# Differential attention with its scores made twice: once with queries on partitions for the row maxima, once with keys on partitions for the weights

## The chip, the cores and the metric

The kernel runs on one core of a Trainium2 chip. The metric is the device time of one execution in microseconds (us), the median over executions. One core has five engines that run their own instruction streams and meet at semaphores: PE (TensorE, matrix products and transposes), DVE (VectorE), ACT (ScalarE), POOL (GpSimd) and SP (SyncE, which here issues the DMAs). Products are accumulated in eight PSUM banks of 128 partitions x 512 f32.

## The reference

One layer with 2048 rows (queries and keys) of width 1024. A normed input is projected into three groups of heads: stick-breaking attention (8 heads), differential attention (4 heads) and cross-attention into 256 memory tokens (4 heads). The gated results are joined, multiplied by the output weights, normed and added to the input. The change concerns the differential heads: each has two maps m of scores, of 32 dimensions, and one value matrix of 64 columns.

```
sc = einsum('bqhmd,bkhmd->bhmqk', qb, k) * scale
allowed = key_chunk[None, :] <= q_chunk[:, None]        # chunks of 64 rows
p = softmax(where(allowed, sc, -inf), axis=-1)
a = p[:, :, 0] - lam * p[:, :, 1]
o = einsum('bhqk,bkhe->bqhe', a, v)
y_df = rmsnorm(o, g_subln) * (1 - lambda_init) * silu(gate)
```

## The kernel before

The stages follow one another in the span: norm, value and gate projections (to about 372 us), stick-breaking attention (to 1195), memory cross-attention with the query and key projections of the differential heads beside it (to 1491), differential attention (to about 1904), and the output projection (16 blocks of 128 rows, each 48 products of 128x512 and 8 transposes).

Differential attention runs in 32 slots (`N_SL`). A slot is one head and two blocks of 128 queries, a big and a small one, which together see 17 blocks of keys. Its scores come in six units (`df_units`): PE multiplies with the queries as weights (L801) and adds a mask to the block on the diagonal (L804), so queries lie on partitions and keys along the free axis. The scores are negated, so the row maximum is a minimum: DVE takes it from PSUM (`df_min`, L1499, and L1503 where a row has two units), ACT makes the exponentials with that minimum as bias and their sums in the same instruction (`df_exp`, L1143). A unit of up to 1024 keys takes two PSUM banks, and three such pairs of banks rotate. DVE works out the reciprocals and the weight of the second map (`df_stats`), ACT scales that map (`df_weigh`, L1152), POOL subtracts it from the first (L1665). PE then transposes the 17 blocks of weights (`df_turn`, L827) into bank 6, ACT and DVE copy them to SBUF in turns (L1162, L1529), and PE multiplies with the values as weights (`df_values`, L843: 64 x 128 results). The result is turned back (L853) and normed. The queues are written out by hand: in a slot the six score units of slot s stand between the transposes and values of slot s-2.

Around it: the last step of cross-attention writes its result rows into one of two buffers (`acc`, L1476), whose store to DRAM (`y_scr`, L459) must land before the buffer is used again; SP issues the load of the differential queries and keys (`load_qk`) among those stores. POOL clears padding rows of the query and key tiles (L1655). At the end, PE waits for the last normed batch, then for the gated rows (`yb`, L1595), before the first transposes (L880) and products (L892 to L894) of the output stage.

Of the kernel before, what the change touches and what calls it, by code (L numbers as in the profile page):

```python
# [38 lines left out]
P = 128  # L39
# [50 lines left out]
N_SL = DF_H * SB // 2  # L90
UNITS = 6
GROUPS = (4, 4, 3, 3, 3)
GROUP_AT = tuple(sum(GROUPS[:g]) for g in range(len(GROUPS)))
N_GR = len(GROUPS)
PAIR = (SB + 1) * P
KEYS = 8 * P


def df_pair(s):
    k = s % (SB // 2)  # L100
    return s // (SB // 2), SB - 1 - k, k


def df_units(s):

    h, big, small = df_pair(s)
    return ([(big, first, first, keys, m) for m in range(2) for first, keys in ((0, KEYS), (KEYS, (big + 1) * P - KEYS))]
            + [(small, (big + 1) * P, 0, (small + 1) * P, m) for m in range(2)])


def df_blocks(s, g):

    h, big, small = df_pair(s)
    every = [(0, big, kb) for kb in range(big + 1)] + [(1, small, kb) for kb in range(small + 1)]
    return every[GROUP_AT[g]:GROUP_AT[g] + GROUPS[g]]


EVAC_ACT = (0, 2, 4)


def evacs(G, on_act):

    return sum((g % N_GR in EVAC_ACT) == on_act for g in range(G))


OUT_ROWS = [row for k in range(SB // 2) for row in (SB - 1 - k, k)]
WO_SLOT = {5 + 3 * k: k for k in range(DC)}
def build(nc, x, mem, positions, w_wide, w_narrow, w_out, g_pre, g_post, g_mem, g_subln,
          df_lambda, const_sq, const_col, out):
    ctx = ExitStack()  # L130
    with ctx:
# [27 lines left out]
        with ExitStack() as a:  # L159

            p2 = sb("p2", [P, 2, PAIR], F32, a)
            at = sb("at", [P, 3, TQ], F32, a)
            osb = sb("osb", [P, 2, 4, HD], F32, a)
            osq = sb("osq", [P, 4, HD], F32, a)
            ots = sb("ots", [HD, TQ], F32, a)
# [41 lines left out]
        with ExitStack() as last:  # L207
            wo_hi = sb("wo_hi", [P, DC, D], F32R, last)
            wo_lo = sb("wo_lo", [P, DC, D], F32R, last)
            with ExitStack() as a:  # L210

                df_qk = [[sb(f"df_{n}{u}", [P, 2, S], F32R, a) for n in ("q", "k")] for u in range(2)]
                df_q, df_k = ([df_qk[u][n] for u in range(2)] for n in range(2))
                p1 = sb("p1", [P, 3, PAIR], F32, a)
                v2 = sb("v2", [P, SB, HD], F32, a)
            yb = sb("yb", [P, 4, D], F32, last)
            gb = sb("gb", [P, 4, D], F32, last)
# [3 lines left out]
            ob = sb("ob", [P, 2, D], F32, last)  # L221
            gpost_b = sb("gpost_b", [P, D], F32, last)
# [96 lines left out]
        def _(sp):  # L319
# [181 lines left out]
            for k in range(2):  # L501
                load_wo(k)
# [1222 lines left out]
```

## Time and profile before

| what | value |
|---|---|
| median of 3 executions | 2110.27 us (2102.15 to 2114.96) |
| the profiled execution, its own time | 2109.54 us |
| its span (first to last instruction) | 2107.7 us |
| mean granted clock of PE | 0.928 of full |
| busy PE / DVE / ACT / POOL | 1895.4 / 1346.4 / 1087.5 / 557.1 us |
| busy, differential stage 1520 to 1901: PE / DVE / ACT / POOL | 330.53 / 307.25 / 296.91 / 165.37 us |

The 1.8 us between span and time lie around the program. Busy time of PE is counted from modelled ends of pipelined products, so the starts of successive products say more about what one costs than its duration. A granted clock of 1 is 2.4 GHz and 0.5 is 1.2 GHz; a value between them is the mean over a stretch that had both.

### The profile page before, as it was taken

The numbers are of one execution on the slowest core, as the hardware profiler recorded it, in microseconds if no ns is written. First come the engines' busy times: TensorE is split into PE (matmuls) and PEld (weight loads), VectorE is DVE, ScalarE is ACT, GpSimd is POOL, SyncE is SP. The second block draws the span as 40 slices with busy tenths as digits, with TensorE's granted clock in tenths as the row PEclk, the third lists the DMA queues.
The fourth block names the chain that finished last, engine by engine and source line by source line (L and its number), as shares of the span: only waits on it lengthen the run. The fifth ranks groups of instructions, "written<-read, shape, count | busy, mean of one in ns | idle before, by whom it ended". The sixth has DMA issues, their size and how long they took to land.

```text
span 2107.7 us, 34253 instructions
## 1 busy us (share of the span) xinstructions
PE 1895.4 (90%) x11552; PEld 1604.3 (76%) x11552; DVE 1346.4 (64%) x2805; ACT 1087.5 (52%) x2406; POOL 557.1 (26%) x438
## 2 busy tenths in 40 slices
PE   6999998899999999999999689998688889888998
PEld 6999997777877777777777577776466656667886
DVE  7606886576767676767676724444578888864544
ACT  6421111566666665656665523343477878872221
POOL 0000000344444443434343400102143444440000
PEclk9999998899999898989898869998689999989999
DMA  6322132001010101010100112425502122024542
GB/s 219 100 65 65 65 104 70 6 7 25 5 25 5 25 5 25 5 25 6 25 12 19 46 60 63 144 81 139 115 6 70 38 60 54 6 85 156 191 148 80
DMA packets 121867, 129.29 MB, mean 61 GB/s; under 512 B 81936, under 2 KB 94992, under 8 KB 120464
## 3 DMA queue, kind: packets, MB, share of 16 engines
q1 hardware_dynamic: 121744, 127.86, 20.9%
q8 instruction: 52, 0.85, 0.2%
q14 instruction: 71, 0.58, 0.1%
HBM read 85.89 MB, written 41.94 MB: 61 GB/s over the span
## 4 chain that ended last, share of the span: by engine, by line
PE 68%; DVE 15%; ACT 8%; issue 7%; DMA 2%; POOL 1%; SPq 0%; DVEq 0%; ACTq 0%; POOLq 0%
PE ps L658 6%; PE ps L612 6%; PE ps L613 5%; PE ps L614 5%; PE ps L644 4%; PE ps L599 4%; PE ps L601 4%; PE ps L600 4%; DVE small L1499 4%; PE ps L843 3%; PE ps L892 3%; PE ps L893 3%; PE ps L894 3%; PE ps L632 3%; PE ps L801 2%
## 5 line engine op out<-in xcount | busy, mean ns | idle before, releaser
L1639 POOL TENSOR_TENSOR ring_r<-ring,sp_hi 128x512 fp32r<-128x512 f32 (+1 forms) x320 | 358.8, 1121 | 833.2 <-DVE sp_hi L1362 833.2
L658 PEld LDWEIGHTS ps<-v,ring 128*128 128x128 f32 x2176 | 303.8, 202 | 37.3 <-issue 13.3
L658 PE MATMUL ps<-v,ring 128*128 128x65 f32 x2176 | 299.8, 280 | 4.9 <-ACT ring L1017 3.3
L1005 ACT ACTIVATE ring<-ps 128x512 f32<-128x512 f32 (+1 forms) x320 | 170.3, 532 | 250.2 <-PE ps L633 188.9
L1665 POOL TENSOR_TENSOR p<-p 128x1024 f32<-128x1024 f32 (+4 forms) x96 | 170.5, 1788 | 258.4 <-ACT p L1152 258.4
L612 PE MATMUL ps<-ht_hi,w_hl 128*128 128x512 f32 x448 | 202.5, 452 | 15.6 <-DVE sb_s L1389 7.9
L599 PE MATMUL ps<-w_hl,ht_hi 128*128 128x256 f32 x768 | 213.5, 278 | 0.7 <-DVE w_hl L1240 0.6
L600 PE MATMUL ps<-w_hl,ht_hi 128*128 128x256 f32 x768 | 213.3, 278 | 0.0
L601 PE MATMUL ps<-w_hl,ht_lo 128*128 128x256 f32 x768 | 213.2, 278 | 0.0
L1359 DVE SCALAR_TENSOR_TENSOR ring<-ring,ps 128x512 f32<-128x512 f32 (+1 forms) x320 | 191.7, 599 | 29.1 <-ACT ring L1010 28.1
L1376 DVE SCALAR_TENSOR_TENSOR acc<-ps,acc 128x256 f32<-128x256 f32 (+3 forms) x288 | 108.6, 377 | 138.7 <-PE ps L658 131.0
L1143 ACT ACTIVATE p<-ps,small 128x1024 f32<-128x1024 f32 (+4 forms) x192 | 164.2, 861 | 56.9 <-DVE small L1503 51.2
L1017 ACT ACTIVATE ring<-ps 128x512 f32<-128x512 f32 (+1 forms) x320 | 170.1, 532 | 39.9 <-PE ps L644 36.8
L1499 DVE TENSOR_REDUCE small<-ps 128x1 f32<-128x1024 f32 (+4 forms) x192 | 168.9, 906 | 31.5 <-PE ps L804 21.0
L613 PE MATMUL ps<-ht_lo,w_hl 128*128 128x512 f32 x448 | 183.6, 410 | 0.0
L614 PE MATMUL ps<-ht_hi,w_hl 128*128 128x512 f32 x448 | 182.3, 407 | 0.0
L1010 ACT ACTIVATE ring<-ring 128x512 f32<-128x512 f32 (+1 forms) x320 | 180.6, 564 | 1.6
L843 PE MATMUL ps<-at,v 128*64 128x128 f32 x1088 | 163.1, 293 | 0.0
L632 PE MATMUL ps<-sb_ma,sb_s 128*128 128x512 f32 (+1 forms) x320 | 139.9, 437 | 24.0 <-DVE sb_s L1389 21.5
L644 PE MATMUL ps<-sp_hi,negtri 128*128 128x512 f32 (+1 forms) x320 | 133.7, 418 | 30.7 <-POOL ring_r L1639 30.7
L801 PE MATMUL ps<-df_k,df_q 128*128 128x512 f32 (+3 forms) x320 | 117.5, 454 | 36.1 <-ACT p L1143 35.0
L600 PEld LDWEIGHTS ps<-w_hl,ht_hi 128*128 128x128 f32 x768 | 145.3, 189 | 0.0
(185 smaller groups left out, 4010.6 us busy)
## 6 DMA issues: line engine op xcount, KB each, us to landing
w_raw<-in_w_narrow SPq DMA_DIRECT2D x18, 512.0 KB, 4.1
xb<-in_x SPq DMA_DIRECT2D x16, 512.0 KB, 3.9
gate_scr<-ring SPq DMA_DIRECT2D x64, 128.0 KB, 1.8
qk_scr<-w_hl SPq DMA_DIRECT2D x32, 256.0 KB, 3.4
gb<-gate_scr SPq DMA_DIRECT2D x16, 512.0 KB, 3.7
yb<-y_scr SPq DMA_DIRECT2D x16, 512.0 KB, 4.7
xr<-in_x SPq DMA_DIRECT2D x16, 512.0 KB, 4.2
out_y<-ob SPq DMA_DIRECT2D x16, 512.0 KB, 2.9
```

The source lines that it names most:

```text
L599: pe.matmul(dst, ht_hi[:, dc, s:s + P], w_hi(WIDE, dc), start=(dc == 0), stop=False)
L600: pe.matmul(dst, ht_hi[:, dc, s:s + P], w_lo(WIDE, dc), start=False, stop=False)
L601: mm = pe.matmul(dst, ht_lo[:, dc, s:s + P], w_hi(WIDE, dc), start=False, stop=(dc == DC - 1))
L612: pe.matmul(ps[:, bank, :], w_hi(NARROW, dc), ht_hi[:, dc, cols], start=(dc == 0), stop=False)
L613: pe.matmul(ps[:, bank, :], w_hi(NARROW, dc), ht_lo[:, dc, cols], start=False, stop=False)
L614: mm = pe.matmul(ps[:, bank, :], w_lo(NARROW, dc), ht_hi[:, dc, cols], start=False, stop=(dc == DC - 1))
L632: pe.matmul(z, sb_s[:, kb * P:(kb + 1) * P], sb_ma[:, cols], start=True, stop=False)
L644: mm = pe.matmul(ps[:, Z_BANK[i % 5], j0 * P:TQ], negtri[:], part[:, i % 4, j0 * P:TQ], start=False, stop=True, skip_group_check=True)
L658: mm = pe.matmul(ps[:, 4 + i % 2, j * (HD + 1):(j + 1) * (HD + 1)], ring[:, 4 + i % 2, j * P:(j + 1) * P], v1[:, kb, :], start=True, stop= ...
L843: mm = pe.matmul(ps[0:HD, 7, o0:o0 + P], v, at[:, G % 3, n * P:(n + 1) * P], start=(kb == 0), stop=(kb == row))
L1499: least = nc.vector.tensor_reduce(df_stat(s, (0, 2, 0, 2, 6, 6)[j] + m), df_ps(j)[:, 0:keys], AXX, ALU.min)
L1639: nc.gpsimd.tensor_tensor(ring_r[:, i % 4, j0 * P:], ring[:, i % 4, j0 * P:], sp_hi[:, i % 4, j0 * P:].bitcast(F32), ALU.subtract).then_in ...
```

## The change

Differential attention is made in 32 passes (`DF_PASS`): a head, a group of four query blocks (512 queries, t = 0 to 3), and a map m. A pass has 4t+4 steps, one for each block of 128 keys, 320 in all (`DF_STEPS`).

- Row scores: 320 products with queries on partitions (`df_rows`, banks 0 to 2, 512 keys or fewer), 128 of them with a mask. DVE takes the minimum of each (`df_least`), then the least of a row's minima, splits it into a high and a low part and PE puts both on two rows of 512 (`df_maxima`, bank 5). ACT copies them into padding rows 96 and 97 of the query tile; the same padding rows of the key tile hold -1.
- Scores again: 320 products with keys on partitions (`df_scores`, banks 3 and 4), 128 masked. The padding rows subtract the minimum within the product. ACT makes the exponentials straight into `pt` (`df_exp`, three buffers), which is the left side that the values need: no transposes, copies, `df_weigh` or POOL difference of weights.
- Values: `pt` is now the weights of PE and v the moving side (1088 products of 65 columns, f32 as before). The 65th column is one, so it gives the sums. DVE scales by their reciprocals (`df_take`); POOL subtracts the two maps' results (128x256) and squares them.
- `df_schedule` sets how far row scores run ahead of the steps: two in most of the first slots, then one for each step, at most 21 ahead, and none in the last 20.
- Cross-attention has four result buffers in place of two. All four padding memsets stand on POOL ahead of the differential stage, and two are repeated when a query tile is used again. The subtraction for the low part of the output weights moves from DVE (L1591) to POOL.
- The output stage takes rows in natural order; its first loads, gating, transposes and splits are issued within the last slots of attention, and the store of the last attention batch after the second block has begun.

```diff
+DF_PASS = [(h, t, m) for h in range(DF_H) for t in range(NT) for m in range(2)]
+DF_STEPS = [(p, kb, max(0, kb - 4 * t)) for p, (h, t, m) in enumerate(DF_PASS) for kb in range(4 * t + 4)]
+N_DS = len(DF_STEPS)
+DF_FIRST = [DF_STEPS.index((p, 0, 0)) for p in range(len(DF_PASS))] + [N_DS]
+DF_HEAD = N_DS // DF_H
+DF_ROWS = [(p, j, c) for p, (h, t, m) in enumerate(DF_PASS) for j in range(4) for c in range(t + 1)]
...
+    first = -8
+    need = {s: max([0] + [DF_FIRST[p + 1] for p in range(len(DF_PASS)) if DF_FIRST[p] - 5 <= s]) for s in range(first, N_DS)}
+    for s in range(N_DS - 2, first - 1, -1):
+        need[s] = max(need[s], need[s + 1] - 2)
+    need[first - 1] = 0
+    for s in range(first, N_DS):
+        need[s] = max(need[s], min(need[s - 1] + (1 + s % 2 if s >= 0 else 0), s + 21, N_DS))
+    return need
+DF_UNTIL = df_schedule()
+DF_START = min(s for s in DF_UNTIL if DF_UNTIL[s]) - 1
+M_SLOT = {p: min(s for s in DF_UNTIL if DF_UNTIL[s] >= DF_FIRST[p + 1]) + 3 for p in range(len(DF_PASS))}
...
+OUT_ROWS = list(range(SB))
...
+        def m_rows(k):
+            return acc[:, k % 2, k // 2 % 2 * 2:k // 2 % 2 * 2 + 2, :]
...
+                if s == DF_FIRST[-8] + 28:
+                    sp.dma_start(gpost_b[:], g_post.broadcast_to((P, D))).then_inc(gpost_in, 16)
+                    for i in range(4):
+                        load_y(i)
+                    sp.wait_ge(df_z, DF_FIRST[-9])
+                    for u in range(2):
+                        load_xr(u)
...
+                if i == 1:
+                    store_batch(N_B - 1)
...
-            def df_turn(s, g):
...
-                    mm = pe.transpose(ps[:, 6, n * P:(n + 1) * P], p1[:, s % 3, (first + n) * P:(first + n + 1) * P], ident[:])
...
-                    mm = pe.matmul(ps[0:HD, 7, o0:o0 + P], v, at[:, G % 3, n * P:(n + 1) * P], start=(kb == 0), stop=(kb == row))
...
+            def df_rows(n):
...
+                if n >= 3:
+                    pe.wait_ge(df_mn, n - 2)
+                w = TQ if c < t else (j + 1) * P
+                mm = pe.matmul(ps[:, n % 3, 0:w], df_q[u][:, m, row * P:(row + 1) * P], df_k[u][:, m, c * TQ:c * TQ + w],
+                               start=True, stop=True)
+                if c == t:
+                    mm = pe.matmul(ps[:, n % 3, w - P:w], ident_b[:], df_mask_qk[:], start=False, stop=True,
+                                   skip_group_check=True)
+                mm.then_inc(df_n, 1)
+            def df_maxima(p):
+                pe.wait_ge(df_hl, p + 1)
+                if p:
+                    pe.wait_ge(df_m, p)
+                for j in range(4):
+                    mm = pe.matmul(ps[0:2, 5, j * P:(j + 1) * P], mhl[:, p % 2, j, :].bitcast(F32), ident[:], start=True, stop=True)
+                mm.then_inc(df_mt, 1)
+            def df_scores(s):
...
+                if kb == 0:
+                    pe.wait_ge(df_m, p + 1)
+                if s >= 2:
+                    pe.wait_ge(df_e, s - 1)
+                mm = pe.matmul(ps[:, 3 + s % 2, j0 * P:TQ], df_k[u][:, m, kb * P:(kb + 1) * P],
+                               df_q[u][:, m, t * TQ + j0 * P:(t + 1) * TQ], start=True, stop=True)
+                if kb >= 4 * t:
+                    mm = pe.matmul(ps[:, 3 + s % 2, j0 * P:(j0 + 1) * P], df_mask_qk[:], ident_b[:], start=False, stop=True,
+                                   skip_group_check=True)
+            def df_values(s):
...
+                if kb == 0 and p >= 2:
+                    pe.wait_ge(df_a, p - 1)
+                pe.wait_ge(df_e, s + 1)
+                v = v2 if h % 2 else v1
+                for j in range(j0, 4):
+                    mm = pe.matmul(df_out(m)[:, j, :], pt[:, s % 3, j * P:(j + 1) * P], v[:, kb, :],
+                                   start=(kb == 0 and j == 0), stop=(kb == 4 * t + j), skip_group_check=True)
...
+            for s in range(DF_START, N_DS + 2):
+                for n in range(DF_UNTIL.get(s - 1, N_DS), DF_UNTIL.get(s, N_DS)):
+                    df_rows(n)
+                for p in M_AT[s]:
+                    df_maxima(p)
+                if 0 <= s < N_DS:
+                    df_scores(s)
+                if 2 <= s:
+                    df_values(s - 2)
+                if s == N_DS - 8:
+                    pe.wait_ge(df_mn, N_DS)
+                    out_transposes(0)
+            pe.wait_ge(df_e, N_DS)
...
-            def df_exp(s, j):
...
-                nc.scalar.activation(dst, df_ps(j)[:, 0:keys], ACT.Exp, bias=bias, scale=-1.0, accum_out=total).then_inc(df_e, 1)
-            def df_weigh(s, part):
...
+            def df_maxima(p):
+                act.wait_ge(df_mt, p + 1)
+                nc.scalar.activation(df_q[h % 2][3 * DQ:3 * DQ + 2, m, t * TQ:(t + 1) * TQ], ps[0:2, 5, :], ACT.Copy).then_inc(df_m, 1)
+            def df_exp(s):
+                j0 = DF_STEPS[s][2]
+                if s >= 3:
+                    act.wait_ge(df_o, s - 2)
+                act.wait_ge(df_z, s + 1)
+                nc.scalar.activation(pt[:, s % 3, j0 * P:], ps[:, 3 + s % 2, j0 * P:], ACT.Exp, scale=-1.0).then_inc(df_e, 1)
...
-                    if k >= 2:
-                        dve.wait_ge(m_yout[k % 2], 16 * (k // 2))
+                    if k >= 4:
+                        dve.wait_ge(m_yout[k % 4], 16 * (k // 4))
...
+            def df_least(n):
...
+                nc.vector.tensor_reduce(mins[:, p % 2, j, c:c + 1], ps[:, n % 3, 0:w], AXX, ALU.min).then_inc(df_mn, 1)
...
+                    nc.vector.tensor_reduce(least, mins[:, p % 2, :, 0:t + 1], AXX, ALU.min).then_inc(df_ml, 1)
...
+                    nc.vector.tensor_copy(mhl[:, p % 2, :, 0], least).then_inc(df_mh, 1)
...
+                    nc.vector.tensor_tensor(mhl[:, p % 2, :, 1], least, mhl[:, p % 2, :, 0].bitcast(F32), ALU.subtract).then_inc(df_hl, 1)
+            def df_take(p):
+                b, m = divmod(p, 2)
+                rc = df_col(b, 4 * m)
+                dve.wait_ge(df_o, DF_FIRST[p + 1])
+                if b >= 2:
+                    dve.wait_ge(df_y, b - 1)
+                nc.vector.reciprocal(rc, df_out(m)[:, :, HD]).then_inc(df_rc, 1)
+                dve.wait_ge(df_rc, p + 1)
+                if m:
+                    nc.vector.tensor_scalar(df_col(b, 8), rc, lam, None, ALU.mult).then_inc(df_kap, 1)
+                    dve.wait_ge(df_kap, b + 1)
+                    rc = df_col(b, 8)
+                if b >= 2:
+                    dve.wait_ge(df_yok, b - 1)
+                nc.vector.tensor_tensor((ot2 if m else osb)[:, b % 2], df_out(m)[:, :, 0:HD],
+                                        rc.unsqueeze(2).broadcast_to((P, 4, HD)), ALU.mult).then_inc(df_a, 1)
...
+            def df_norm(b):
+                dve.wait_ge(df_y0, b + 1)
+                newton(df_col(b, 16), df_col(b, 24), df_col(b, 28), df_col(b, 32), df_nr, 4 * b)
...
+            for s in range(DF_START, N_DS + 3):
+                for n in range(DF_UNTIL.get(s - 1, N_DS), DF_UNTIL.get(s, N_DS)):
+                    df_least(n)
+                for p in EVAC_AT[s - 3]:
+                    df_take(p)
+                for b in BATCH_AT[s - 7]:
+                    df_variance(b)
+                for b in BATCH_AT[s - 11]:
+                    df_norm(b)
+                if s in (N_DS - 24, N_DS - 20, N_DS - 16):
+                    out_gate((s - N_DS + 24) // 4)
+                if s == N_DS - 5:
+                    out_lo(0)
...
-            for x in df_qk[0]:
-                nc.gpsimd.memset(x[3 * DQ:P, :, :].bitcast(F32), 0.0).then_inc(df_pad[0], 1)
-                    nc.gpsimd.tensor_tensor(a, a, p2[:, s % 2, first:end], ALU.subtract).then_inc(df_a, 1)
+            for u in range(2):
+                for dst, value in zip(df_qk[u], (0.0, -1.0)):
+                    nc.gpsimd.memset(dst[3 * DQ:P, :, :].bitcast(F32), value).then_inc(df_pad[u], 1)
...
+            def df_difference(b):
...
+                nc.gpsimd.tensor_tensor(y, y, ot2[:, b % 2], ALU.subtract).then_inc(df_y, 1)
...
+                nc.gpsimd.tensor_tensor(osq[:], y, y, ALU.mult).then_inc(df_sq, 1)
...
+                    nc.gpsimd.tensor_tensor(wo_lo[:, k, :], w_raw[:, (k % 2) * D:(k % 2 + 1) * D], wo_hi[:, k, :].bitcast(F32),
+                                            ALU.subtract).then_inc(wo_lo_ok, 1)
```

PE, in the middle of the stage before: scores (L801) of 512 keys or fewer with a mask (L804), transposes of weights p (L827), value products (L843).

```order
L801 MATMUL ps<-df_k,df_q 128x512 x3
L801 MATMUL ps<-df_k,df_q 128x384
L804 MATMUL ps<-df_mask_qk,ident_b 128x128
L827 MATMUL ps<-ident,p 128x128 x4
L843 MATMUL ps<-at,v 64x128 x3
L801 MATMUL ps<-df_k,df_q 128x512 x2
L827 MATMUL ps<-ident,p 128x128 x4
L843 MATMUL ps<-at,v 64x128 x4
```

PE, in the middle of the stage after: row scores L786 with mask L789, transposed scores L811 with mask L814, values L830.

```order
L811 MATMUL ps<-df_q,df_k 128x128
L814 MATMUL ps<-ident_b,df_mask_qk 128x128
L830 MATMUL ps<-v,pt 128x65 x3
L786 MATMUL ps<-df_k,df_q 128x384
L789 MATMUL ps<-df_mask_qk,ident_b 128x128
L811 MATMUL ps<-df_q,df_k 128x512
L830 MATMUL ps<-v,pt 128x65 x2
L786 MATMUL ps<-df_k,df_q 128x512
L811 MATMUL ps<-df_q,df_k 128x512
```

The transposes are gone; each step now has a row score, a score and a run of one to four value products.

PE, at the end of the stage after: the last scores and values, the output stage's transposes (L840) and its first products (L856 to L858).

```order
L811 MATMUL ps<-df_q,df_k 128x128
L814 MATMUL ps<-ident_b,df_mask_qk 128x128
L830 MATMUL ps<-v,pt 128x65 x6
L840 MATMUL ps<-ident,yb 128x128 x8
L856 MATMUL ps<-wo_hi,yt_hi 128x512
L857 MATMUL ps<-wo_lo,yt_hi 128x512
```

The first block's transposes stand eight steps earlier, so only the second block's lie between the last values and the first output product.

DVE, in the middle of the stage after: minima of row scores (L1420), least of a row (L1424), its split (L1428, L1430), then the taking of a pass's results (L1439, L1447).

```order
L1420 TENSOR_REDUCE mins<-ps 128x1 x4
L1424 TENSOR_REDUCE small<-mins 128x4
L1428 CAST mhl<-small 128x4
L1430 TENSOR_TENSOR mhl<-small,mhl 128x4
L1420 TENSOR_REDUCE mins<-ps 128x1 x2
L1439 RECIPROCAL small<-ps 128x4
L1447 TENSOR_TENSOR osb<-ps,small 128x256
```

No copy of transposed weights stands between the minima any more.

## Rows read from the trace of the kernel before

**Rows 1.** Windows by stage: us, then busy time of each engine, granted PE clock, DMA.

```profile
core 0: us, PE busy (x) PEld busy (x) DVE busy (x) ACT busy (x) POOL busy (x), PEclk, DMA share, GB/s
372.00:1195.00 823.00, 758.02 (x4308) 644.74 (x4306) 577.83 (x1374) 527.24 (x1117) 358.75 (x320) 0.93 0.06 14
...
1464.00:1491.00 27.00, 15.66 (x75) 14.37 (x76) 6.25 (x19) 6.62 (x21) 3.51 (x2) 0.50 0.68 142
1491.00:1520.00 29.00, 17.53 (x61) 11.10 (x61) 18.94 (x30) 16.33 (x33) 5.12 (x3) 0.55 0.73 166
1520.00:1901.00 381.00, 330.53 (x2078) 243.30 (x2077) 307.25 (x609) 296.91 (x612) 165.37 (x93) 0.93 0.18 44
...
1912.00:2107.00 195.00, 187.24 (x880) 155.97 (x880) 90.25 (x188) 43.19 (x126) 0.00 (x0) 0.99 0.43 154
1226.00:1250.00 24.00, 20.88 (x97) 20.75 (x98) 6.49 (x25) 7.02 (x27) 0.00 (x0) 0.52 0.15 44
```

**Rows 2.** Waits from 1520 to 1901: us in total, times, longest us.

```profile
ACT p L1143 <- DVE small L1503: 35.7, 22, 3.9
...
DVE at L1529 <- PE ps L827: 25.9, 28, 3.5
PE ps L801 <- ACT p L1143: 23.5, 17, 3.2
```

**Rows 3.** Groups by form, 1490 to 1904: busy us, mean ns, idle before.

```profile
L1499 DVE TENSOR_REDUCE small<-ps 128x1 f32<-128x512 f32 x16 | 10.9, 683 | 1.0 <-PE ps L804 0.9
L1143 ACT ACTIVATE p<-ps,small 128x512 f32<-128x512 f32 x16 | 10.9, 681 | 0.0
...
L1499 DVE TENSOR_REDUCE small<-ps 128x1 f32<-128x256 f32 x16 | 6.6, 415 | 1.7 <-PE ps L804 1.7
```

**Rows 4.** PE timeline in stick-breaking attention: start, duration, instruction.

```profile
804.56 0.39 PE L632 MATMUL ps<-sb_ma,sb_s 128*128 128x512 f32 x1
804.78 0.40 PE L633 MATMUL ps<-sb_mb,sb_s 128*128 128x512 f32 x1
805.02 0.23 PE L635 MATMUL ps<-sb_mask,ident_b 128*128 128x128 bf16 x1
805.06 0.48 PE L644 MATMUL ps<-sp_hi,negtri 128*128 128x512 f32 x1
805.38 0.40 PE L644 MATMUL ps<-ring_r,negtri 128*128 128x512 f32 x1
805.61 1.00 PE L658 MATMUL ps<-v,ring 128*128 128x65 f32 x8
806.42 0.42 PE L632 MATMUL ps<-sb_ma,sb_s 128*128 128x384 f32 x1
806.68 0.34 PE L633 MATMUL ps<-sb_mb,sb_s 128*128 128x384 f32 x1
```

**Rows 5.** Timeline, end of differential attention and start of the output stage.

```profile
1895.80 1.09 PE L843 MATMUL ps<-at,v 128*64 128x128 f32 x8
...
1900.07 1.52 PE L843 MATMUL ps<-at,v 128*64 128x128 f32 x12
...
1908.31 3.65 PE L880 MATMUL ps<-ident,yb 128*128 128x128 f32 x16 [5.57 <-DVE yb L1595]
...
1912.34 0.77 PE L892 MATMUL ps<-wo_hi,yt_hi 128*128 128x512 f32 x1 [0.39 <-DVE yt_lo L1601]
```

**Rows 6.** Timeline, last steps of cross-attention; idle before in brackets.

```profile
1461.38 2.68 DVE L1468 TENSOR_SCALAR small<-small 128x2 f32<-128x2 f32 x1
...
1468.11 22.91 SPq L459 DMA_DIRECT2D y_scr<-acc  x6
...
1481.52 0.17 DVE L1474 RECIPROCAL small<-small 128x2 f32<-128x2 f32 x1 [10.52 <-DMA y_scr<-acc]
...
1490.36 0.29 DVE L1476 TENSOR_TENSOR acc<-ps,small 128x128 f32<-128x128 f32 x1
```

**Rows 7.** Source view of one small DVE operation: minimum, median, longest ns.

```profile
L1551 DVE TENSOR_TENSOR small<-small x16: 161/2182/2346, 1560.0 to 1904.3; 128x4 f32<-128x4 f32 x16
```

More of the change, by code:

```diff
@@ L87 @@
 N_MT = (M_H // 2) * SB
[L90 to L108, printed above, removed]
@@ L128, in build @@
+WO_SLOT = {20 + 36 * k: k for k in range(DC)}
 def build(nc, x, mem, positions, w_wide, w_narrow, w_out, g_pre, g_post, g_mem, g_subln,
@@ L210, in build @@
             with ExitStack() as a:
[L212 to L217, printed above, removed]
+                df_even = [sb(f"df_{n}0", [P, 2, S], F32R, a) for n in ("q", "k")]
             yt_hi = sb("yt_hi", [P, 2, DC, P], F32R, last)
@@ L488, in load_y @@
             def load_y(i):
-                row, first = OUT_ROWS[i], (DF_H - 1) * SB // 4
+                row = OUT_ROWS[i]
+                b = (DF_H - 1) * NT + i // 4
                 if i == 0:
@@ L780, in _ @@
                     x_project(e)
[L783 to L789 removed]
+            def df_rows(n):
+                p, j, c = DF_ROWS[n]
+                h, t, m = DF_PASS[p]
+                u, row = h % 2, 4 * t + j
+                if n == 0:
                     pe.wait_ge(m_y, N_MT)
@@ L791, in df_scores @@
                     pe.wait_ge(df_x2, len(X_D))
-                if s in (0, 8) and j == 0:
-                    pe.wait_ge(df_pad[u], 2)
-                if s % 8 == 0 and j in (0, 1, 4):
-                    part = (0, 1, 4).index(j)
-                    pe.wait_ge(df_in[u][part], (96, 48, 48)[part] * (s // 16 + 1))
-                if U >= 3:
-                    pe.wait_ge(df_e, U - 2)
-                for g in range(-(-keys // TQ)):
-                    w = min(TQ, keys - g * TQ)
-                    mm = pe.matmul(ps[:, 2 * (j % 3) + g, 0:w], df_q[u][:, m, row * P:(row + 1) * P],
-                                   df_k[u][:, m, first + g * TQ:first + g * TQ + w], start=True, stop=True)
@@ L803, in df_scores @@
-                if first + keys == (row + 1) * P:
-                    mm = pe.matmul(ps[:, 2 * (j % 3) + g, w - P:w], ident_b[:], df_mask_qk[:], start=False, stop=True,
+                if n % DF_HEAD == 0:
+                    pe.wait_ge(df_pad[u], 2 + h // 2)
+                    pe.wait_ge(df_in[u][0], 96 * (h // 2 + 1))
+                if n % DF_HEAD == DF_FIRST[2]:
+                    pe.wait_ge(df_in[u][1], 96 * (h // 2 + 1))
+                if n >= 3:
+                    pe.wait_ge(df_mn, n - 2)
```

457 lines of the change are left out of this document (144 added, 313 removed).

## The prediction

> **What bounds the kernel now.** I read the windows by stage first [rows 1]. In the middle of differential attention (1520 to 1901) no engine is full: of 381 us PE is busy 330.53, DVE 307.25 and ACT 296.91, at a granted clock of 0.93. The waits of that stretch [rows 2] close a ring: ACT's exponential waits for DVE's minimum (35.7 us), DVE's copy waits for PE's transposes (25.9), PE's scores wait for ACT to free a unit (23.5). So the stage runs at the pace of a chain through DVE, ACT and PE with three rotating units, and none of the three would pass it by itself. The output stage is another case: PE is busy 187.24 of 195 us at 0.99, so it is PE's own work. The change does not touch its products, and I leave its length as it is.
>
> The frame is thus from the last result of cross-attention (1490.36 + 0.29 = 1490.65 [rows 6]) to the first output product (1912.34 [rows 5]): 421.7 us. What the change does is decided there, and in the cross-attention steps just ahead.
>
> **What it takes off.** PE loses 544 transposes of weights, ACT and DVE lose their copies, ACT loses `df_weigh` and the sums beside the exponential, POOL the subtraction of weights. DVE keeps its minima: a minimum over 512 keys takes 683 ns and one over 256 keys 415 [rows 3]. Of the row scores 224 are 512 wide and 32 each are 384, 256 and 128 wide. With 550 for 384 (halfway between the two) and 280 for 128 (the same step down again), that is 224 x 0.683 + 32 x (0.55 + 0.415 + 0.28) = 193 us; some twelve small operations in each of 32 passes, at about 0.2, add some 77: 270 us. ACT does 320 exponentials of at most 0.681 [rows 3], 218 us at most, and 32 copies of the maxima at the same price, 22: 240. Both are below what they do now. The old ring of waits is then open, since a step has its own three row banks, two score banks and three `pt` buffers.
>
> **What it puts on PE.** The second set of scores and the turned value products are PE work, so I add PE up at full clock, by starts of successive products in a stretch of stick-breaking attention that has the same forms [rows 4].
>
> - Values: a run of four products (eight records) starts at 805.61 and the next product at 806.42, so 0.81. That next product of 384 columns then takes 0.26 to its successor, where 384/512 of 0.23 is 0.17; so 0.09 of the run's end is paid there, and a run is 0.89 to 0.90: 0.223 for each product. 1088 x 0.223 = 243. The low end is 0.81 / 4, which gives 220.
> - Scores, both sets: 0.23 for 512 columns (804.56 to 804.78, 805.38 to 805.61), 0.17 for 384, half of 0.23, 0.12, for 256, and no less than that for 128, whose weights still have to be loaded: 2 x (224 x 0.23 + 32 x (0.17 + 0.12 + 0.12)) = 129.
> - Masks: from 804.56 to 805.61 stand four products of 512 and one mask; 1.05 - 4 x 0.23 = 0.13, nearly 0.14 with 0.2275 for a product. 256 x 0.14 = 36. The low end is the start to start of the mask, 0.04: 10.
> - Maxima: 128 f32 products of two records. In the rows before the last values [rows 5], runs of eight and of twelve records took 1.09 and 1.52 us, (1.52 - 1.09) / 4 = 0.108 for a record. 256 x 0.108 = 28.
> - The start: the first step waits for the first pass's four minima, three small DVE operations (161 ns for one undisturbed [rows 7]), the turn by PE and ACT's copy, while PE has other row scores to do: 6, an estimate between nothing and the whole chain at its longest (4 x 0.683 + 3 x 0.161, eight records of 0.108 at half the clock, a copy of 0.681: 5.6, and the first products and semaphores between).
> - The end: before, PE went from its last values (1900.07 + 1.52) to the first output product at 1912.34, with a wait of 5.57 for the gated rows [rows 5]. Now the first block is gated, turned and split ahead of time, and one block of transposes remains: 2.
>
> The sum is 243 + 129 + 36 + 28 + 6 + 2 = 444 us. **That alone is more than the 421.7 that the whole stage takes now**, waits included: PE loses transposes (544 x 2 records x 0.108 = 118) and its value products keep two records, but each now costs 0.223 in place of about 0.216, and scores, masks and maxima come anew.
>
> To this comes the clock. It stood at 0.50 from 1464 to 1491 and at 0.55 from 1491 to 1520 [rows 1]: the stage starts at the low level, after PE had waited on a store. If it stays so for the same 29 us, that costs 29 x 0.45 = 13. Whether it stays full afterwards the trace leaves open: the output stage has 0.99, while both attention stages have 0.93, stick-breaking with PE busy 758.02 of 823 us too. 0.93 over the rest would cost 444 x 0.07 / 0.93 = 33. I take a third, 11, because PE's waits of before mostly go. So 444 + 13 + 11 = 468 us, 46.3 longer than 421.7.
>
> **The steps before it.** In the last steps of cross-attention DVE sits idle for 10.52 us on a store from the two-buffer `acc` [rows 6]: the store waits in a queue entry of 22.91 us behind the load of queries and keys. Four results follow, to 1490.65. With four buffers the first two of them need no store any more, and the last two may follow the landing at 1481.5 at once: about 1482.7, a gain of 8.0. The bounds are nothing (if the fourth store lands late) and the whole 10.52. POOL now has four memsets ahead of the stage in place of two; one such memset stretched a small DVE operation to 2.68 us (161 ns undisturbed). That falls before 1481.5, where the store is the later of the two, so I price it at nothing; if the store is not the later one, it is 2 x 2.5 = 5 more.
>
> **What is added as waits.** DVE's split of the minima goes before PE's `df_maxima`, with every later score queued behind it on PE. It is placed three slots after the last row score of its pass, and a slot is 0.23 + 0.23 + 0.89 = 1.35 us, so it has some 4 us for about 1.5 of work. POOL's work for a pair of passes (four operations on 256 columns) and the wo_lo subtractions have more than 20 us for each pair and no one waits for them in the first place. DVE is no longer held by wo_lo.
>
> **Forecast:** 2109.54 + 46.3 - 8.0 = 2147.8, from the profiled execution, which is 0.7 under the median. A measurement tells about 1% from no change here, so 2089 and 2131 are the bounds of "same".
>
> **Rivals.**
>
> - *The clock stays low in long stretches.* A step has PE waiting for weights in its value run, much as the projections beside cross-attention do: from 1226 to 1250 PE was busy 20.88 of 24 us, weight loads 20.75, and the clock was 0.52 all the same [rows 1]. Against it speaks the 0.93 of stick-breaking attention, which has the same value runs but twice the wide products beside them. At a mean of 0.88 the sum is 444 / 0.88 + 13 = 518, which gives 2198; from 0.93 on it counts as this case. 2170 to 2215, chance 0.20. The Trainium skill, "TensorE: Matmul & The Clock Gate", section "A second HAM failure mode: psum-queue depth-cycling", says of another kernel that short idle times of PE between groups of products, with PSUM banks in rotation, make its clock swing between the two levels; the rows bear out a mean between the two, and not what set it.
> - *DVE becomes the bound, through POOL.* A small DVE operation with two SBUF inputs took 161 ns undisturbed and 2182 in the median, when POOL was subtracting [rows 7]. L1430, on the way to the maxima, is of that kind. It decides once the way to the maxima is longer than its three slots, 3 x 1.35 = 4.05 us, and PE then waits with every score behind it: 32 passes x about 1.5 = 48 more, 2196. Against it: POOL's operations are now few and 256 columns wide, but for eight subtractions of wo_lo. Chance 0.05. The Trainium skill, "SBUF — State Buffer", section "Who interferes with whom", has DVE and POOL share a pair of ports under an exclusive lock; the 2182 agrees with it.
> - *Not slower: the value run costs its start to start and no more.* If the 0.09 behind a run and the mask's 0.14 are not paid again where a row score or a score of 512 columns stands next, the sum is 220 + 129 + 10 + 28 + 6 + 2 = 395, and with a clock that rises at once 2109.5 + 395 - 421.7 - 8.0 = 2075; with the slow start, 2088. It decides where a plain step (two scores, four values) takes 1.27 us or less in place of 1.35. Chance 0.09.
> - *In between, no difference.* A run of 0.85, a mask of 0.09, and only the slow start: 231 + 129 + 23 + 28 + 8 + 13 = 432, 2112. From 2089 to 2131, chance 0.22.
> - *The change does not do what it says*: the stall at the end of cross-attention stays, or the memsets take its place. 8 more, 2156, within the forecast's own spread.
>
> **Chances and range.** The forecast from 2131 to 2170 has 0.44, and it is where the terms of nearest kind lead. Slower by over 1%: 0.44 + 0.20 + 0.05 = 0.69; same 0.22; faster 0.09. For 8 in 10 I leave out the faster case, the lowest part of "same", and what lies above 2205: 2095 to 2205.
>
> **What would show it.** In the changed kernel's profile: PE is the engine that others wait for in the differential stage, with DVE near 270 us and ACT near 240 of some 460; a plain step in the middle repeats every 1.35 us at full clock; a run of four values holds 0.81 to 0.90 us; the clock is at the low level for the first 30 us of the stage; no idle time of DVE on `y_scr<-acc` of 10 us stands at the end of cross-attention; the first output product comes within 3 us of the last values. I am wrong if a plain step takes well under 1.3 us, if the mask costs nothing, or if PE waits on the maxima or the exponentials in each pass, and the clock can move it by 30 us either way.

## The result, and the profile after

The changed kernel takes 2131.07 us in the median of four executions (2130.94 to 2134.91), the kernel before 2110.17 (2102.15 to 2114.96): a ratio of 1.0083, with an interval of 1.0055 to 1.0112. A second set gave 2132.01 against 2115.89, 1.0085 (1.0070 to 1.0099). It is slower, as forecast, but by 0.8% where 1.8% was forecast: 2131 stands on the line between the forecast's band (2131 to 2170) and the band that the prediction called no difference.

The windows by stage of the changed kernel; each line answers to one of [rows 1].

```profile
core 0: us, PE busy (x) PEld busy (x) DVE busy (x) ACT busy (x) POOL busy (x), PEclk, DMA share, GB/s
372.00:1195.00 823.00, 757.87 (x4279) 643.82 (x4278) 571.90 (x1359) 525.40 (x1112) 355.86 (x317) 0.93 0.06 14
1467.00:1489.00 22.00, 17.43 (x92) 15.80 (x92) 9.17 (x19) 7.24 (x24) 14.33 (x5) 0.57 0.94 203
1489.00:1500.00 11.00, 9.75 (x42) 6.17 (x43) 7.37 (x21) 1.67 (x3) 0.13 (x1) 0.61 0.92 198
1500.00:1520.00 20.00, 20.00 (x152) 16.43 (x150) 13.32 (x33) 8.03 (x16) 1.34 (x2) 1.00 0.55 136
1520.00:1901.00 381.00, 381.00 (x2891) 333.10 (x2891) 223.51 (x515) 175.60 (x342) 63.41 (x66) 1.00 0.18 49
1933.00:2129.00 196.00, 188.11 (x890) 156.39 (x888) 92.01 (x196) 43.66 (x128) 2.72 (x4) 0.99 0.40 141
```

From 1500 us on PE is busy in every microsecond of the differential stage, at a clock of 1.00; DVE and ACT have fallen to 223.51 and 175.60 of 381. The ring of waits of [rows 2] is gone: in the waits of 1500 to 1933 no product of PE stands among those that wait, and the longest waits of ACT and DVE are for PE. Columns: us in total, times, longest.

```profile
ACT pt L1113 <- PE ps L811: 109.3, 150, 1.4
DVE mins L1420 <- PE ps L786: 94.7, 135, 1.6
```

PE's timeline in the middle of the stage has a masked step (from 1700.73) and a plain one (from 1702.22).

```profile
1700.73 0.47 PE L786 MATMUL ps<-df_k,df_q 128*128 128x512 f32 x1
1701.05 0.23 PE L789 MATMUL ps<-df_mask_qk,ident_b 128*128 128x128 bf16 x1
1701.09 0.48 PE L811 MATMUL ps<-df_q,df_k 128*128 128x512 f32 x1
1701.41 1.00 PE L830 MATMUL ps<-v,pt 128*128 128x65 f32 x8
1702.22 0.47 PE L786 MATMUL ps<-df_k,df_q 128*128 128x512 f32 x1
1702.53 0.39 PE L811 MATMUL ps<-df_q,df_k 128*128 128x512 f32 x1
1702.76 1.00 PE L830 MATMUL ps<-v,pt 128*128 128x65 f32 x8
1703.57 0.31 PE L786 MATMUL ps<-df_k,df_q 128*128 128x128 f32 x1
```

The plain step takes 1703.57 - 1702.22 = 1.35 us, the masked one 1.49. The run of values is 0.81 to the next start, and the row score behind it 0.31 in place of 0.23: the two parts of the predicted 0.89.

The end of cross-attention and the end of the stage, from the timeline; they answer to [rows 6] and [rows 5].

```profile
1467.45 3.51 POOL L1537 MEMSET df_q<- 32x4096 f32 x1
1474.78 14.98 SPq L447 DMA_DIRECT2D y_scr<-acc  x6
1488.43 0.17 DVE L1396 RECIPROCAL small<-small 128x2 f32<-128x2 f32 x1 [3.92 <-DMA y_scr<-acc]
1489.03 0.29 DVE L1398 TENSOR_TENSOR acc<-ps,small 128x128 f32<-128x128 f32 x1
...
1931.62 1.50 PE L830 MATMUL ps<-v,pt 128*128 128x65 f32 x12
1932.96 1.04 PE L840 MATMUL ps<-ident,yb 128*128 128x128 f32 x8
1933.75 0.49 PE L856 MATMUL ps<-wo_hi,yt_hi 128*128 128x512 f32 x1
```

Between the two profiled executions the span grew by 21.6 us (2129.3 against 2107.7), and it comes from four places. From the last result of cross-attention to the first output product: 1933.75 - 1489.32 = 444.4 in place of 421.7, 22.7 more. From the first padding memset to that last result: 21.87 in place of 30.12, 8.25 less. The output stage: 195.5 in place of 195.4. And 6.9 lie ahead of the memset, in stages that the change doesn't touch (below, "once more").

### The profile page after: what moved, and what is told of

Same layout as the page of the kernel before. It is cut to its first block, busy times and chain, and to the rows that moved or that the text cites. A ratio compares the mean times of both kernels' runs of the same rounds, so it can differ in the third digit from the quotient of the medians.

```text
span 2129.3 us, 36151 instructions
## 1 busy us (share of the span) xinstructions
PE 1990.6 (93%) x12736; PEld 1735.3 (81%) x12736; DVE 1268.8 (60%) x2747; ACT 974.1 (46%) x2150; POOL 461.9 (22%) x419
## 4 chain that ended last, share of the span: by engine, by line
PE 79%; DVE 8%; ACT 5%; issue 5%; DMA 2%; POOL 1%; SPq 0%; DVEq 0%; ACTq 0%; POOLq 0%
PE ps L830 11%; PE ps L645 6%; PE ps L599 6%; PE ps L600 5%; PE ps L601 5%; PE ps L586 4%; PE ps L587 4%; PE ps L588 4%; PE ps L631 4%; PE ps L786 4%; PE ps L811 4%; PE ps L858 3%; PE ps L857 3%; PE ps L856 3%; PE ps L619 3%
## 5 line engine op out<-in xcount | busy, mean ns | idle before, releaser
L830 PEld LDWEIGHTS ps<-v,pt 128*128 128x128 f32 x2176 | 284.0, 192 | 12.9
L1420 DVE TENSOR_REDUCE mins<-ps 128x1 f32<-128x512 f32 (+2 forms) x320 | 192.6, 610 | 162.5 <-PE ps L786 94.7
L830 PE MATMUL ps<-v,pt 128*128 128x65 f32 x2176 | 284.1, 270 | 0.0
L1113 ACT ACTIVATE pt<-ps 128x512 f32<-128x512 f32 (+1 forms) x320 | 170.5, 533 | 197.0 <-PE ps L811 109.3
L588 PEld LDWEIGHTS ps<-w_hl,ht_lo 128*128 128x128 f32 x768 | 144.7, 188 | 0.0
```

Of the source, the lines that this page charges most:

```text
L588: mm = pe.matmul(dst, ht_lo[:, dc, s:s + P], w_hi(WIDE, dc), start=False, stop=(dc == DC - 1))
L830: mm = pe.matmul(df_out(m)[:, j, :], pt[:, s % 3, j * P:(j + 1) * P], v[:, kb, :], start=(kb == 0 and j == 0), stop=(kb == 4 * t + j), ski ...
L1420: nc.vector.tensor_reduce(mins[:, p % 2, j, c:c + 1], ps[:, n % 3, 0:w], AXX, ALU.min).then_inc(df_mn, 1)
```

## The experiments

Stage times here run from the last result of cross-attention to the first output product, as in the prediction. Ratios are against the kernel before, run on the same chip.

**Row scores without masks.** In `df_rows`:

```diff
-                if c == t:
-                    mm = pe.matmul(ps[:, n % 3, w - P:w], ident_b[:], df_mask_qk[:], start=False, stop=True,
-                                   skip_group_check=True)
```

> The changed kernel without the 128 masks of the row scores (the minimum then also covers keys of the diagonal block that are not allowed, which moves the subtracted maximum and leaves the softmax as it is). Theory (PE is full in the differential stage and its time is the sum of starts of its products): a masked row costs 0.14 more than a plain one (1.49 against 1.35 us for a step), so 128 x 0.14 = 18 us less, about 2113. Rival (a mask of 0.04 hides beside the next weight load, the rest is paid anyway): 128 x 0.04 = 5 less, about 2126. Rival (DVE's minima set the pace): no change, 2131.

Measured: 2117.46 us, 1.0015 (0.9995 to 1.0036); the stage 430.3. That is 14.1 less than 444.4, 0.11 for each of 128 masks: nearer to the theory's 0.14 than to 0.04, and far from nothing. (Less than 1 us of it is a shorter low stretch at the start, 6.4 us in place of 8.2.) PE's sum sets the stage.

**No maxima.** `df_rows`, `df_maxima` and `df_least` are not called, their waits move to `df_scores`:

```diff
-                for n in range(DF_UNTIL.get(s - 1, N_DS), DF_UNTIL.get(s, N_DS)):
-                    df_rows(n)
-                for p in M_AT[s]:
-                    df_maxima(p)
```

> The changed kernel without row scores, minima and maxima: nothing is subtracted before the exponential, which for these inputs gives the same softmax but would overflow for large scores. Theory (sum of PE's products at full clock): row scores, their masks and the turning of maxima hold 94 + 8 + 32 us by starts, and some 27 of that moves to the next score (the end of the value run is paid by whichever product follows): 107 less, and some 6 less at the start; about 2018, PE still full, clock 1.00. Rival (without the row scores PE waits for ACT's exponentials in each step, and its clock falls to 0.93 as in stick-breaking attention): 25 to 30 less of a gain, about 2045.

Measured: 2293.38 us, 1.0839 (1.0797 to 1.0881). With less work the stage grew to 606.3 us, 162 more than the changed kernel's. Both expectations fell. Its windows:

```profile
1490.00:1520.00 30.00, 30.00 (x131) 27.87 (x130) 3.21 (x13) 8.85 (x19) 2.67 (x4) 0.50 0.63 145
1520.00:2080.00 560.00, 560.00 (x2405) 525.94 (x2405) 45.41 (x157) 167.90 (x328) 64.74 (x66) 0.50 0.13 33
```

From 1490 on PE is busy all the time and waits for nobody, and it is at the low level (0.50, 1.2 GHz) from the start of the stage to 2083.5 us. So a full PE doesn't by itself bring the clock up. It rose when the first eight transposes of the output stage (L846) had run between two steps, as PE's timeline shows:

```profile
2077.66 0.77 PE L817 MATMUL ps<-df_q,df_k 128*128 128x512 f32 x1
...
2079.80 0.77 PE L817 MATMUL ps<-df_q,df_k 128*128 128x512 f32 x1
...
2081.97 1.79 PE L846 MATMUL ps<-ident,yb 128*128 128x128 f32 x8
2083.52 0.47 PE L817 MATMUL ps<-df_q,df_k 128*128 128x512 f32 x1
...
2084.64 0.48 PE L817 MATMUL ps<-df_q,df_k 128*128 128x512 f32 x1
```

A plain step takes 2.14 us ahead of the rise and 1.12 behind it. The changed kernel starts at the same low level, and there it rose at 1497.5, 8 us into the stage, while row scores stood close together. In all seven profiles of kernels whose stage begins with row scores, and no wide products ahead, it rose 6 to 14 us into the stage.

**No maxima, with wide products ahead.** As the last, and between cross-attention and the stage:

```diff
+            def warm(count):
+                pe.wait_ge(df_x2, len(X_D))
+                for _ in range(count):
+                    pe.matmul(ps[:, 5, :], negtri[:], negtri[:].unsqueeze(1).broadcast_to((P, 4, P)), start=True, stop=True)
...
+            warm(32)
```

> The changed kernel without maxima (as in the run without row scores: nothing is subtracted before the exponential), and with 32 products of 512 columns, whose results nobody reads, ahead of the first score. Without them the stage ran at a clock of 0.508 from end to end, with PE busy all the time: 606 us. Theory (the level is taken over from what went before: the step's mix does not raise a low clock, but keeps a full one as long as PE has no waits): the wide products raise the clock, and it stays full: 32 products cost some 10 to 14 us, the stage 606 x 0.508 = 308, in all about 2000. Rival (the step's mix pulls the clock down again after some steps): between, up to 2293. Rival (wide products do not raise it either, since the load of queries and keys or something else held it down): 2300.

Measured: 2022.59 us, 0.9571 (0.9549 to 0.9592), the fastest of the study (it leaves out the maxima); the stage 334.3. First PE's timeline at its start, then a window of the stage.

```profile
1487.88 8.70 PE L773 MATMUL ps<-negtri 128*128 128x512 f32 x32
1496.42 0.40 PE L822 MATMUL ps<-df_q,df_k 128*128 128x512 f32 x1
```

```profile
1500.00:1820.00 320.00, 319.73 (x2577) 301.76 (x2576) 50.92 (x172) 177.44 (x353) 67.69 (x70) 1.00 0.27 71
```

The 32 products take 8.5 us, the clock rises at 1490.4 and is 1.00 to the end of the stage. The same steps run at either level, by what stood ahead of them: 606.3 or 334.3 us. The theory was right on the level, and its 2000 was 23 short: the stage is 20 longer than its 308 plus the products' share behind the last result (6.1). Part of that is the step's 2.14 us at the low level, which is 1.9 times its 1.12 and not twice.

**Rows just in time.** In `df_schedule`:

```diff
-        need[s] = max(need[s], min(need[s - 1] + (1 + s % 2 if s >= 0 else 0), s + 21, N_DS))
+        need[s] = max(need[s], need[s - 1])
```

> The changed kernel without the lead of the row scores: each pass's row scores come as late as five steps ahead of the pass allows, two for each step at most. The work is the same. Theory (PE is full and any order without waits takes the same): within 5 us of 2131. Rival (the way to the maxima becomes late, PE waits at the start of passes): 32 passes x 1 us = 30 more, and more if the clock falls with the waits.

Measured: 2147.49 us, 1.0153 (1.0120 to 1.0185); the stage 458.7, 14.3 more. Two waits of PE of 2.3 us on DVE's minima appear, and the clock falls behind each; the second view has windows ahead of the first fall and at both.

```profile
1606.57 3.51 POOL L1583 MEMSET df_q<- 32x4096 f32 x1 [24.14 <-PE ps L814]
...
1607.38 2.73 DVE L1428 CAST mhl<-small 128x4 fp32r<-128x4 f32 x1
...
1608.21 0.48 PE L786 MATMUL ps<-df_k,df_q 128*128 128x512 f32 x1
...
1610.96 0.38 PE L786 MATMUL ps<-df_k,df_q 128*128 128x256 f32 x1 [2.27 <-DVE mins L1420]
...
1725.44 0.38 PE L786 MATMUL ps<-df_k,df_q 128*128 128x256 f32 x1 [2.28 <-DVE mins L1420]
```

The wait has its cause two engines away: beside POOL's memset of padding rows, DVE's cast for the maxima takes 2.73 us (171 ns in the median), and the next minima stand behind it. The second wait repeats this with the memset at 1721.05. In the changed kernel the same memset starts at 1611.00, and its cast there comes only at 1616.15, behind the memset, and takes 0.17 us.

```profile
1500.00:1608.00 108.00, 107.96 (x820) 94.39 (x818) 55.07 (x134) 48.75 (x94) 14.19 (x15) 1.00 0.16 41
1611.00:1615.00 4.00, 4.00 (x18) 2.49 (x18) 2.94 (x8) 0.49 (x1) 0.00 (x0) 0.57 1.02 230
1727.00:1738.00 11.00, 11.00 (x50) 8.15 (x48) 5.36 (x14) 3.41 (x7) 3.41 (x3) 0.53 1.06 212
```

The waits hold 4.6 us; low stretches of 3.4 and 10.3 cost some half of that, 6.9: 11.5 of 14.3. So the waits cost more than twice their own length. One of the four executions took 2532.85 us, at a mean granted clock of 0.708 where the other three had 0.942 to 0.945; it has no profile, and its cause stays open.

**One-record value products.** `pt`, `v1` and `v2` in fp32r, 66 columns (and the buffer of the constants moved, to make room):

```diff
-            pt = sb("pt", [P, 3, TQ], F32, a)
+            pt = sb("pt", [P, 3, TQ], F32R, a)
```

> The changed kernel with weights and values of the value products in the one-record form of f32 (fp32r, of lower precision) and 66 columns in place of 65. Theory (a value product costs its two weight loads, about 0.1 us each, and its columns lie beside them): one record in place of two takes 1088 x 0.1 = 110 us from PE's sum, about 2020 if the clock stays full. DVE's minima (0.68 for a step) would still be under the step of 0.9. Rival (a product has a start-up of its own of 0.2 whatever its records): no change, 2131. Rival (with less streaming in a step the clock is not raised at the start): the stage at half the clock, (444 - 110) x 2 = 670, about 2355.

Measured: 2040.73 us (2031.43 to 2064.80, the profile being of the fastest), 0.9693 (0.9625 to 0.9760); the stage 334.0, 110.4 less, which is 0.101 for each of 1088 second records, as the theory had it; its total of 2020 was 21 short, some 10 of that ahead of the stage. The stick-breaking stage begins some 10 us later in this and the two kernels below that have the same move of buffers; why was not tried. PE's timeline has a run of four in 1701.26 - 1700.81 = 0.45:

```profile
1700.81 0.61 PE L830 MATMUL ps<-v,pt 128*128 128x66 f32 x4
1701.26 0.48 PE L786 MATMUL ps<-df_k,df_q 128*128 128x512 f32 x1
```

PE is no longer full here, but waits for DVE, up to 1.29 us at a time (first a line of its waits from 1510 to 1828), and the level stays at 1.00 all the same (then a window).

```profile
PE ps L786 <- DVE mins L1420: 4.0, 6, 1.3
```

```profile
1515.00:1833.00 318.00, 311.61 (x2191) 256.61 (x2190) 242.50 (x568) 196.94 (x386) 66.30 (x70) 1.00 0.26 68
```

**No maxima, wide products and one record together.** The edits of the three, added.

> No maxima (nothing is subtracted before the exponential), 32 wide products ahead, and one-record value products of lower precision. Theory (the sum of PE's products at full clock, less 110 for the second records): a stage of 334 - 110 = 224 and about 1913. Rival (ACT sets the pace: 320 exponentials of 0.53 in the mean are 171 us, with the handing over of two banks and three buffers PE waits in each step, and the clock falls with the waits): a stage of 260 to 330, 1950 to 2020.

Measured: 2084.24 us (2058.31 to 2087.39), 0.9821 (0.9764 to 0.9879): 62 slower than without the third edit. The stage is 384.3, 50 longer; some 10 more lie ahead of it, in the later start of the earlier stages. Its windows:

```profile
1500.00:1511.00 11.00, 10.42 (x55) 8.26 (x53) 0.91 (x6) 2.55 (x6) 0.13 (x1) 0.96 0.85 195
1511.00:1879.00 368.00, 367.88 (x1487) 329.54 (x1487) 48.27 (x169) 175.28 (x347) 67.47 (x70) 0.50 0.22 58
```

The level was full at 1500.8 and fell at 1511.0, 4 us into the steps, though PE had waited only once, 0.45 us; the kernel with two records had the same wait and kept the level. ACT, busy 175 of 368, was not the bound. The level rose again at 1879.7, 2 us behind eight transposes of the output stage; in the run without maxima it had risen at the end of the same eight. Both expectations fell: in this kernel the level went down with PE full, and the saved work was lost with it. With the waits alike, the mix of a step is the likely cause (besides it the two kernels differ in the move of buffers); what in the mix was not tried.

**Maxima kept.** Unmasked row scores, 32 wide products, one record.

> Maxima kept, row scores unmasked, 32 wide products ahead, one-record value products of lower precision. Theory (sums add): from the 2041 of the run with one-record values 14 less for the masks and 5 less for the low clock at the start: about 2021. Rival (DVE, with 193 us of minima and 70 of other work, now sets the pace of a stage of 310; PE waits and its clock falls): 2040 or more.

Measured: 2028.06 us, 0.9592 (0.9577 to 0.9607); the stage 328.8. The sum was 7 too low. In its stage PE waits for DVE (the lines below, against 4.0 and 1.2 us with one record alone), and the level fell from 1577.3 to 1584.1, behind waits of 0.99 and 0.54 us, and again for the last 2.5 us of the stage; and 5.0 us of the wide products lie behind the last result of cross-attention, which the sum left out.

```profile
PE ps L791 <- DVE mins L1423: 5.9, 9, 1.3
PE ps L801 <- DVE mhl L1433: 2.0, 5, 0.6
```

**Two buffers in the changed kernel, four in the kernel before.** `m_rows` and the waits on `m_yout`:

```diff
-            return acc[:, k % 2, k // 2 % 2 * 2:k // 2 % 2 * 2 + 2, :]
+            return acc[:, k % 2, 0:2, :]
```

> The changed kernel with the result buffers of cross-attention back at two. Theory (the store behind the load of queries and keys sets the end of cross-attention): the wait of some 10 us on the store comes back, 8 us more, about 2139, with the last result 30 us behind the first padding memset as before (22 in the changed kernel). Rival (the four memsets on POOL or the arrival of the loads set the end): no change, 2131.

> The kernel before with four result buffers in cross-attention and nothing else changed. Theory: 8 us less, about 2102. Rival (its first scores need the half of queries and keys that a larger first part of the load brings, and that lands as late as the store): 2 to 3 less, about 2107.

Measured: the changed kernel with two takes 2143.40 us, 1.0126 (1.0086 to 1.0165), with 31.6 us from the first memset to the last result in place of 21.9. The kernel before with four takes 2105.73, 0.9941 (0.9917 to 0.9964), with 21.8 in place of 30.1. Both theories held: 9.7 us more and 8.3 less in that stretch, and by medians on the same chip the kernel before gained 8.6, though its 2105.73 lies nearer to the rival's 2107. The wait stands in the first one's timeline behind the store:

```profile
1475.85 24.34 SPq L447 DMA_DIRECT2D y_scr<-acc  x6
...
1490.70 0.17 DVE L1395 RECIPROCAL small<-small 128x2 f32<-128x2 f32 x1 [11.98 <-DMA y_scr<-acc]
```

**Output stage behind attention.** The calls of `out_gate`, `out_transposes(0)`, `out_hi(0)` and `out_lo(0)` move behind the loop over steps, as here on PE:

```diff
-                if s == N_DS - 8:
-                    pe.wait_ge(df_mn, N_DS)
-                    out_transposes(0)
+            out_transposes(0)
```

> The changed kernel with the first gating, transposes and splits of the output stage behind attention again (its loads stay early). Theory: from the last values to the first output product one gating (1.2 us), one block's transposes (0.9), ACT's and DVE's splits (0.6 and 1.3) and the taking of the last pass (0.8) come in a row in place of 0.8: 5 us more, about 2136. Rival (hidden): no change.

Measured: 2140.12 us, 1.0124 (1.0101 to 1.0147). The stage is 6.8 longer (451.2), of which some 2 are a longer low stretch at its start (12.6 us in place of 8.2) and the rest, some 5, is as the theory had it. The output stage is 2.4 longer (197.9), for the clock fell at 1936.6 in the wait, which the timeline and a window show:

```profile
1937.35 3.65 PE L840 MATMUL ps<-ident,yb 128*128 128x128 f32 x16 [2.22 <-DVE yb L1462]
1941.72 0.76 PE L856 MATMUL ps<-wo_hi,yt_hi 128*128 128x512 f32 x1 [0.72 <-issue]
```

```profile
1937.00:1947.00 10.00, 8.92 (x29) 7.44 (x30) 7.07 (x13) 2.58 (x6) 3.48 (x4) 0.51 0.58 209
```

**Once more.** Both kernels, unchanged.

> The changed kernel once more. Of the 21.6 us between the first two profiled executions 6.9 had come about ahead of the first padding memset, in stages that the change does not touch. Theory (those stages vary from one execution to the next): the changed kernel is 14 us slower by its own stages (22.7 in the differential stage, 8.3 gained in cross-attention), so the ratio is 1.006 to 1.009, and the memset starts anywhere from 1460 to 1468 us in either kernel. Rival (the change makes the earlier stages slower, by its layout): 1.010, with the memset always late.

> The kernel before once more, for a second profile. Theory: its first padding memset starts some us from the 1460.5 of the first profile, as with the other kernels (1464 to 1468). Rival: again at 1460.5.

Measured: the changed kernel has the same stage to 0.1 us (444.4) and its first memset at 1466.7. The kernel before has its memset at 1465.0, not 1460.5, so the earlier stages vary with the execution, and the 6.9 us were for the most part chance; whether the change has a part in the 1.7 that are left is open. The differential stage of the kernel before varies too: 412.4 us, where the first profile had 421.7. Its clock goes with that: the stage was at the low level for 87 us in the first profile and for 57 in this one. Its windows (0.55 and 0.93 in [rows 1]):

```profile
1495.00:1520.00 25.00, 15.54 (x51) 9.83 (x51) 15.56 (x29) 14.96 (x31) 5.13 (x3) 0.66 0.84 192
1520.00:1896.00 376.00, 324.42 (x2087) 238.05 (x2086) 309.62 (x610) 297.72 (x614) 165.48 (x93) 0.95 0.18 45
```

## Why the prediction was off: by its own steps

- **PE becomes the bound, and its sum.** The bound was right, and so was nearly every term; that the sum agrees to 0.4 us is in part luck. 444 us were predicted and 444.4 measured, but the measured stage holds 8.2 us at the low level (1489.3 to 1497.5), which lost some 4 that this sum did not have, while the start, priced at 6, held waits of 0.58 and 0.30 us. Adding up for every product the time to the next start, values hold 223.5, row scores 93.9, scores 77.1, masks 16.6 and maxima 31.7: scores, masks and values together 411.1 where 243 + 129 + 36 = 408 stood. A mask cost 0.11 when 128 of them were taken out, where 0.14 stood, so that term was some 8 us too large; the value's second record cost 0.101, as priced. DVE was busy for 256 us of the stage and ACT for 201, where near 270 and 240 stood.
- **The clock's terms: the step that failed.** 13 us for a slow start of 29 us, and 11 for a third of a mean of 0.93, made 24 of the 468. Measured were 8.2 us at the low level, some 4 us, and none afterwards. The prediction priced the clock as a mean share, taken over from the stages around it. The runs show a level that is held for long or lost. In the changed kernel it was 1.00 from 1497.5 to the end of the stage. It was lost behind waits of 2.3 us (rows just in time, and the output stage behind attention), and it was 0.50 for 590 us, with PE full, where the row scores were left out. The waits are not the whole of it: with one-record values it stayed through waits of up to 1.29 us, and with the maxima left out as well it fell although PE had waited only once, 0.45 us. The change took out PE's waits (some 68 us in the stage before, with 87 us at the low level), so the second term should have been close to nothing; the first was too large because the level rose while the row scores stood close together at the start.
- **Cross-attention.** 8.0 predicted, 8.3 measured, and 9.7 and 8.3 with the buffers alone in either kernel. The four memsets cost nothing that can be told from the spread, as priced: 21.9 and 22.6 us with four of them in the changed kernel's two profiles, 21.8 with two in the kernel before with four buffers.
- **The end.** 2 us predicted for what stands between the last values and the first output product, and 1932.96 to 1933.75 holds 0.8.
- **Added waits.** PE waits for DVE 0.58 us at the first maxima and 0.30 on a minimum, both ahead of 1500, and not behind it. The lead of the row scores is what keeps it so: without it two waits of 2.3 us came, where a memset stretched DVE's cast.
- **The rivals.** "The clock stays low in long stretches" did not happen, but it was near: without the row scores it came about for the whole stage. The Trainium skill, "TensorE: Matmul & The Clock Gate", section "A second HAM failure mode: psum-queue depth-cycling", has the level swing after short idle times of PE; the run with rows just in time agrees (2.27 us of waiting, then 0.57), and the low level of the run without maxima is none of that kind, since PE was never idle there at 0.50. DVE through POOL did not bound the changed kernel, where L1430 took 165 ns at most; but it made both waits of the run with rows just in time, by way of the cast L1428 beside a memset. A plain step took the forecast's 1.35, so the faster case is out. "In between" had 2112, and the time came to the upper edge of its band, with the run of values as forecast and a mask of 0.11, between its 0.09 and the forecast's 0.14; the nearly missing clock terms brought the time there. The stall at the end of cross-attention was not gone whole, but 3.92 us in place of 10.52.

The sum by stages is 22.7 - 8.3 = 14.4 us with the first profile of each kernel and 32.0 - 7.4 = 24.6 with the second, against the 38.3 forecast; medians differ by 20.9 and 16.1. Of the 23.6 us between the stage's 444.4 and 468, some 20 are the clock's terms. Besides, the forecast took the stage of the kernel before, 421.7, from one execution, and that stage varies by 9.

## What to carry to other kernels

Sum PE's work by starts of successive products and price the clock apart from it, as a level that is held or lost: ask what stands just ahead of a stage and whether PE waits in it, not what mean another stage had. Taking work off a full PE can cost more than it gives (the stage grew by 162 us when the row scores were left out, and by 50 when the second records were left out of the kernel without them), and a few wide products ahead, 8.5 us of them, can decide a whole stage. Look also for what a third engine does beside a short operation on the way: a memset made two waits here. Where a store waits behind a large load in one queue, two more buffers are worth most of its wait (8.3 of 10.52 us and 9.7 of 11.98 here).

## What was not expected of the hardware

PE at 0.50 from 1490 to 2083 us while it was busy in every microsecond, and the same steps at 1.00 for 334 us when 32 products of 512 columns stood ahead; with one record less for each value product the level fell again 4 us into the steps and stayed at 0.50 for 369 us. In both kernels that stayed low it rose at the end of eight transposes that had come between two steps, or 2 us behind them. How the level is decided was not measured; only which runs had it.
